# One barrier instead of two between the stages of a decoder step, with semaphores cleared by ranges

## The chip, the cores and the metric

The kernel runs on one core of a Trainium2 chip. The core has five engines with a queue of instructions each: TensorE (PE; its weight loads are shown as PEld), VectorE (DVE), ScalarE (ACT), GpSimd (POOL) and SyncE (SP), which here only issues transfers. Sixteen DMA engines move data between HBM and the on-chip memory. The metric is the device time of one execution in microseconds; the median of several runs counts.

## What is computed

One inference step of a single decoder layer, for a prompt (1 sequence of 1024 tokens) and for samples (8 sequences of 8 new tokens with a cache of 4096 tokens each) that share all weights. Model width 1024, feed-forward width 2816, everything in float32:

```python
h = layer_norm(ALPHA * x + 0.5 * swiglu(x, w_ffn_gate[0], w_ffn_up[0], w_ffn_down[0]), ...)
rq, rk, rv, rg, fq, fk, fv, fl, mq, gl = split(h @ w_in)
ret_out = (silu(rg) * head_norm(retention(rotary(rq), rotary(rk), rv))) @ w_ret_o
fox_out = forgetting_attention(fq, fk, fv, log_sigmoid(fl))   @ w_fox_o    # samples: 32 pages of cache each
mem_out = softmax(mq @ mem_k) @ mem_v                         @ w_mem_o
g = sigmoid(gl + b_gate)
h = layer_norm(ALPHA * h + (g[0] * ret_out + g[1] * fox_out + g[2] * mem_out) @ w_out, ...)
y = layer_norm(ALPHA * h + 0.5 * swiglu(h, w_ffn_gate[1], w_ffn_up[1], w_ffn_down[1]), ...)
```

The outputs are y for both groups and the new keys, values, gates and retention states.

## The kernel before

All 1088 tokens stay on the chip as a tile of 128 rows by 8 x 1092 columns. Each float32 factor of the large products is split into a high part (a cast) and a low part (the remainder), and TensorE adds up three products for each pair of tiles. The feed-forward projections up and gate use a scheme of seven products of half-size blocks.

The program is a sequence of fifteen stages, each a function `phase_...` with one `nc.Block()`: load of the memory, up 0, down 0, norm-in, retention, attention-in, cross-prompt, cross-sample, fox-prompt, mix-bias, sample, out-norm, up 1, down 1, final. Inside a block each of the five engines has a program of its own (`@block.sync`, `@block.gpsimd`, `@block.tensor`, `@block.scalar`, `@block.vector`), with loops over tiles of weights, and all order between engines is by semaphores: an instruction adds to one when it is done, another engine waits for a value. Most semaphores count up from zero within a stage and are made by `g.sem(name)`, which notes them in `self.sems`. A few live through the whole program (those of the class `Weights`, and those that carry transfers from one stage to the next, such as `x_back`, `hid_ok`, `k_ok`); these are made directly and are not in the list.

A block ends with a barrier of its own over all five engines; its instructions bear the line of the `with nc.Block()`, such as 426 for the first stage and 2911 for the sample stage. Behind every block `build_step` calls `g.end_phase()`. There GpSimd sets each of the stage's semaphores to zero (line 235, one instruction each), a second barrier over all engines follows (line 236: a drain and an event on each engine), and the numbers go back to the pool of free semaphores. New ones are taken from the pool's front, and returned ones are put at its end. So numbers come round again within the program.

Some transfers cross a boundary on purpose. The up stages ask for the next stage's first weights, the hidden tiles and the residual (`down_load`, `reload_x`) before they end; the first stage and out-norm store the activations (`store_x`); mix-bias asks for the first keys of the sample stage.

What opens a stage differs. In norm-in (line 1402 on) TensorE waits for two memsets by GpSimd; in cross-prompt (2066 on) for a copy of the queries by GpSimd at line 2081; in the sample stage (2911 on) TensorE turns keys that are already there, while GpSimd clears its ring at line 2971 and issues the transfers of bias rows, gate weights and values. In most others it waits for a transfer or for ScalarE and VectorE, which split the first tiles of weights.

Of the kernel before, what the change touches and what calls it, by code (L numbers as in the profile page):

```python
# [117 lines left out]
class Chain:  # L118


    def __init__(self, sem, base=0):
        self.sem, self.base, self.n = sem, base, 0
# [94 lines left out]
        mm.then_inc(self.done[s], 1)  # L217


class Build:  # L220


    def __init__(self, nc, ctx, io):
        self.nc, self.ctx, self.io = nc, ctx, io
        self.sems = []

    def sem(self, name):

        self.sems.append(self.nc.alloc_semaphore(name))
        return self.sems[-1]  # L230

    def end_phase(self):

        for sem in self.sems:
            self.nc.gpsimd.sem_clear(sem)
        self.nc.all_engine_barrier()  # L236
        for sem in self.sems:
            self.nc.release_semaphore(sem)
        self.sems = []

    def sb(self, ctx, name, shape, dt=F32):
        return ctx.enter_context(self.nc.sbuf_tensor(name, shape, dt))
# [3429 lines left out]
```

## Time and profile before

| | |
|---|---|
| median of 3 runs | 3319.87 us (3319.83 to 3326.34) |
| the profiled execution | 3322.62 us, of it span 3320.6 us |
| TensorE busy | 3082.7 us (93%), granted clock 0.965 of full on average |
| VectorE, ScalarE, GpSimd busy | 38%, 29%, 32% |
| moved by DMA | 362.68 MB, 109 GB/s over the span |

The span goes from the first to the last instruction on the core; about 2 us of an execution lie outside it. Waits, drains, events and clears are not counted as busy time; they appear under the name of an engine's queue, such as ACTq. A granted clock of 1.00 is 2.4 GHz for TensorE, 0.50 is 1.2 GHz.

### The profile page before, as it was taken

To read this page: it belongs to the slowest core of one execution; us is meant where nothing else is said; L and a number is where in the kernel's file an instruction comes from. 1 tells how busy PE (TensorE), PEld (TensorE's weight loads), DVE (VectorE), ACT (ScalarE), POOL (GpSimd) and SP (SyncE) were. 2 spreads that over 40 slices of the span, in tenths; PEclk is the share of its full clock that TensorE was granted. 3 is DMA by queue.
4 is the path that set the end of the run, shared out by engine and by line. 5 is a ranking of instruction groups with operands and counts; after the bars stand their busy time and mean duration, and the time that the engine had idled before them with its cause. 6 is when DMAs were issued, how large, how long until landed. Compare 5 with 4: busy or idle time off the path is not lost. (4 is left out here: it accounts for less than half of the span.)

```text
span 3320.6 us, 60339 instructions
## 1 busy us (share of the span) xinstructions
PE 3082.7 (93%) x22136; PEld 2829.7 (85%) x22136; DVE 1255.3 (38%) x2353; ACT 976.7 (29%) x1953; POOL 1059.0 (32%) x1080
## 2 busy tenths in 40 slices
PE   7999998999998998788999999999895999998997
PEld 6999998998897898555888777777695999998997
DVE  6433333234407332555121033333536333333335
ACT  5333333001201111345100044444245333332002
POOL 0444442333220221022211155555271444442331
PEclk9999999999998999899999999999897999999998
DMA  7222214221102212210211199999442222214212
GB/s 229 79 77 77 77 65 162 71 82 41 42 26 59 58 39 68 95 46 23 62 51 41 46 320 336 326 335 333 129 128 65 78 77 77 77 59 172 98 58 79
DMA packets 289046, 362.68 MB, mean 109 GB/s; under 512 B 19232, under 2 KB 204012, under 8 KB 287604
## 3 DMA queue, kind: packets, MB, share of 16 engines
q1 hardware_dynamic: 264148, 284.99, 26.6%
q0 software_dynamic: 24736, 75.52, 6.6%
q8 instruction: 102, 1.67, 0.2%
q14 instruction: 60, 0.49, 0.0%
HBM read 314.24 MB, written 46.20 MB: 109 GB/s over the span
## 5 line engine op out<-in xcount | busy, mean ns | idle before, releaser
L801 PE MATMUL u_b<-xc_hi_f,u_w_hi 128*128 128x272 f32 x2464 | 717.7, 291 | 35.3 <-DVE br L900 15.0
L801 PE MATMUL u_b<-xc_hi_f,u_w_lo 128*128 128x272 f32 x2464 | 715.7, 290 | 0.0
L801 PE MATMUL u_b<-xc_lo_f,u_w_hi 128*128 128x272 f32 x2464 | 712.2, 289 | 0.0
L801 PEld LDWEIGHTS u_b<-xc_hi_f,u_w_hi 128*128 128x128 f32 x2464 | 466.5, 189 | 36.8 <-issue 36.8
L801 PEld LDWEIGHTS u_b<-xc_lo_f,u_w_hi 128*128 128x128 f32 x2464 | 467.5, 190 | 0.0
L801 PEld LDWEIGHTS u_b<-xc_hi_f,u_w_lo 128*128 128x128 f32 x2464 | 466.4, 189 | 0.0
L770 POOL TENSOR_TENSOR u_w_lo<-br,u_w_hi 128x512 fp32r<-128x512 f32 x231 | 298.5, 1316 | 335.8 <-ACT u_w_hi L822 335.8
L900 DVE TENSOR_TENSOR br<-br,u_b 128x272 f32<-128x272 f32 x440 | 184.2, 435 | 552.4 <-PE u_b L801 545.5
L834 ACT COPY br<-u_b 128x272 f32<-128x272 f32 x352 | 126.5, 386 | 424.5 <-PE u_b L801 423.3
L1082 DVE SCALAR_TENSOR_TENSOR br<-f_acc,br 128x1092 f32 x80 | 103.5, 1294 | 323.6 <-PE f_acc L214 323.6
L2968 POOL DMA_DIRECT2D br<-cache_fox_v x256 | 138.4, 541 | 176.7 <-PE d_ov L3050 141.9
L822 ACT CAST u_w_hi<-br 128x512 fp32r<-128x512 f32 x238 | 148.4, 624 | 93.8 <-PE u_b L801 82.3
L770 POOL TENSOR_TENSOR u_w_lo<-mem,u_w_hi 128x512 fp32r<-128x512 f32 x63 | 81.3, 1305 | 295.3 <-ACT u_w_hi L822 295.3
L3005 PEld LDWEIGHTS d_ktp<-ident_sb,br 128*128 128x128 f32 x1024 | 117.3, 143 | 39.4 <-issue 35.3
L3005 PE MATMUL d_ktp<-ident_sb,br 128*128 128x128 f32 x1024 | 139.6, 280 | 5.5 <-PEq L236 5.0
L170 POOL CAST w_hi_first<-mem 128x512 fp32r<-128x512 f32 (+1 forms) x52 | 40.3, 775 | 303.0 <-issue 110.0
L2708 PE MATMUL mo_acc<-br,mo_raw 128*128 128x364 f32 x384 | 120.0, 469 | 0.0
L214 PE MATMUL f_acc<-h_hi,w_hi_last 128*128 128x364 f32 x480 | 106.2, 329 | 11.3 <-DVE h_lo L1070 11.3
L2708 PEld LDWEIGHTS mo_acc<-br,mo_raw 128*128 128x128 f32 x384 | 72.5, 190 | 40.8
L214 PE MATMUL a_acc<-x_hi,w_hi_att 128*128 128x364 f32 x408 | 95.1, 341 | 12.7 <-DVE w_lo_att L191 12.7
L214 PE MATMUL f_acc<-h_hi,w_lo_last 128*128 128x364 f32 x480 | 106.4, 330 | 0.0
L214 PE MATMUL f_acc<-h_lo,w_hi_last 128*128 128x364 f32 x480 | 106.2, 329 | 0.0
(450 smaller groups left out, 6347.9 us busy)
## 6 DMA issues: line engine op xcount, KB each, us to landing
br<-cache_fox_k SPq DMA_DIRECT2D x256, 256.0 KB, 5.6
br<-cache_fox_v POOLq DMA_DIRECT2D x256, 256.0 KB, 5.5
hid_d<-br SPq DMA_DIRECT2D x44, 544.0 KB, 3.1
mem<-w_ffn_down SPq DMA_DIRECT2D x80, 256.0 KB, 2.9
mem<-w_out SPq DMA_DIRECT2D x24, 512.0 KB, 4.1
mem<-w_ffn_gate SPq DMA_DIRECT2D x11, 1024.0 KB, 5.6
br<-w_ffn_up SPq DMA_DIRECT2D x11, 1024.0 KB, 5.5
br<-w_ffn_gate SPq DMA_DIRECT2D x11, 1024.0 KB, 5.6
```

The source lines that it names most:

```text
L170: self.nc.gpsimd.tensor_copy(hi, raw).then_inc(self.high[s], 1)
L214: mm = self.nc.tensor.matmul(out[:, b, 0:width], w[s][:, k, :], x[:, k, b * width:(b + 1) * width], start=(k == 0 and first), stop=(k == k ...
L770: nc.gpsimd.tensor_tensor(w_lo[:, q], left_factor(g, g.fs, m, q), w_hi[:, q].bitcast(F32), ALU.subtract)\
L801: mm = nc.tensor.matmul(dst, wt[:, q, k, :], src[:, q, k, :], start=(k == 0 and x == 0 and q not in (3, 6)), stop=(k == H - 1 and x == 2), ...
L822: nc.scalar.copy(w_hi[:, q], left_factor(g, g.fs, m, q)).then_inc(high, 1)
L834: nc.scalar.copy(c[to], bank[s][BANK[q]][:, 0:HB]).then_inc(copied, 1)
L900: nc.vector.tensor_tensor(c, c, bank[s][(1, 0, 1, 0, 0)[i]][:, 0:HB], ALU.add).then_inc(out, 1)
L1082: nc.vector.scalar_tensor_tensor(blocks_of(row), acc[s][:, :, 0:TB], 0.5, blocks_of(row), ALU.mult, ALU.add).then_inc(free[s], 1)
L2708: mm = nc.tensor.matmul(acc[1][:, x, 0:TB], raw[i][:, k, :], g.br[:, tiles[i] + k, x * TB:(x + 1) * TB], start=(k == 0), stop=(k == KB - 1))
L2968: pool.dma_start(v_in[:, s, :], io["cache_fox_v"][at[i]].rearrange("t h d -> t (h d)")).then_inc(v_ok[s], 16)
L3005: mm = nc.tensor.transpose(ktp[n % 2][:, c, :], k_in[:, s, c * P:(c + 1) * P], g.ident[:])
```

## The change

`end_phase` no longer has a barrier. Behind the block's own barrier GpSimd sets the semaphores of the ended stage to zero, one instruction for each run of consecutive numbers (`number_ranges`), while the other engines go on into the next stage. The numbers are given back only one `end_phase` later, when the next block's barrier has shown that GpSimd is past the clears; until then they stay in `self.cleared`. So the next stage cannot be given a number that is being cleared. Names get the number of the stage.

```diff
--- before.py
+++ after.py
@@ -217,26 +217,32 @@
         mm.then_inc(self.done[s], 1)
 
 
+def number_ranges(numbers):
+
+    starts = [n for n in numbers if n - 1 not in numbers]
+    stops = [n + 1 for n in numbers if n + 1 not in numbers]
+    return list(zip(starts, stops))
+
+
 class Build:
 
 
     def __init__(self, nc, ctx, io):
         self.nc, self.ctx, self.io = nc, ctx, io
-        self.sems = []
+        self.sems, self.cleared, self.stage = [], [], 0
 
     def sem(self, name):
 
-        self.sems.append(self.nc.alloc_semaphore(name))
+        self.sems.append(self.nc.alloc_semaphore(f"{name}_{self.stage}"))
         return self.sems[-1]
 
     def end_phase(self):
 
-        for sem in self.sems:
-            self.nc.gpsimd.sem_clear(sem)
-        self.nc.all_engine_barrier()
-        for sem in self.sems:
+        for start, stop in number_ranges(sorted(sem.num for sem in self.sems)):
+            self.nc.gpsimd.sem_clear(range(start, stop))
+        for sem in self.cleared:
             self.nc.release_semaphore(sem)
-        self.sems = []
+        self.cleared, self.sems, self.stage = self.sems, [], self.stage + 1
 
     def sb(self, ctx, name, shape, dt=F32):
         return ctx.enter_context(self.nc.sbuf_tensor(name, shape, dt))
```

## Rows read from the trace of the kernel before

**Rows 1.** The page: the span, TensorE's busy time, a queue that loads instructions.

```profile
span 3320.6 us, 60339 instructions
...
PE 3082.7 (93%) x22136; PEld 2829.7 (85%) x22136; DVE 1255.3 (38%) x2353; ACT 976.7 (29%) x1953; POOL 1059.0 (32%) x1080
...
q8 instruction: 102, 1.67, 0.2%
```

**Rows 2.** Busy time of the sample stage: us, each engine, TensorE's clock, DMA share, GB/s.

```profile
1904.60:2364.10 459.50, 442.64 (x4280) 337.84 (x4280) 160.28 (x482) 209.84 (x518) 222.03 (x378) 0.97 0.92 312
```

**Rows 3.** Line 235, all its clears, then at three stage ends: duration, starts.

```profile
L235 POOLq EVENT_SEMAPHORE_RANGE_CLEAR  x275: 37/38/47, 60.8 to 3320.2; - x138
...
L235 POOLq EVENT_SEMAPHORE_RANGE_CLEAR  x8: 38/38/43, 789.6 to 790.0; - x8
...
L235 POOLq EVENT_SEMAPHORE_RANGE_CLEAR  x22: 37/38/42, 1320.2 to 1321.9; - x22
...
L235 POOLq EVENT_SEMAPHORE_RANGE_CLEAR  x45: 37/38/43, 2364.1 to 2367.0; - x45
```

**Rows 4.** The barriers: SyncE's wait in all, then ScalarE's events (from its queue).

```profile
SPq L236 <- PEq L236: 21.5, 15, 3.5
...
L426 ACTq EVENT_SEMAPHORE  x1: 17/17/17, 60.7 to 60.7; - x1
...
L236 ACTq DRAIN  x1: 14/14/14, 60.8 to 60.8; - x1
...
L236 ACTq EVENT_SEMAPHORE  x1: 17/17/17, 62.7 to 62.7; - x1
...
L2911 ACTq EVENT_SEMAPHORE  x1: 17/17/17, 2364.1 to 2364.1; - x1
...
L236 ACTq EVENT_SEMAPHORE  x1: 17/17/17, 2367.7 to 2367.7; - x1
```

**Rows 5.** Timeline at stage starts: start, us, what; in brackets idle time and releaser.

```profile
790.76 0.64 PE L1430 MATMUL r_acc<-h_hi,w_hi_first 128*128 128x364 f32 x1 [5.08 <-POOL eps L1295]
...
1323.30 3.78 PE L2089 MATMUL c_sc<-mem,c_q 128*128 128x256 f32 x8 [6.15 <-POOL c_q L2081]
...
1906.57 1.94 PE L3005 MATMUL d_ktp<-ident_sb,br 128*128 128x128 f32 x8 [5.02 <-PEq L236]
...
3261.24 0.45 PE L1157 MATMUL z_acc<-h_hi,w_hi_last 128*128 128x128 f32 x1 [4.88 <-PEq L236]
```

**Rows 6.** Busy time in three of the gaps: columns as in rows 2.

```profile
60.70:62.70 2.00, 0.00 (x0) 0.00 (x0) 0.00 (x0) 0.00 (x0) 0.00 (x0) 0.50 1.01 366
...
2364.10:2367.70 3.60, 0.00 (x0) 0.00 (x0) 0.00 (x0) 0.00 (x0) 0.00 (x0) 0.50 0.00 0
...
3010.40:3011.80 1.40, 0.00 (x0) 0.00 (x0) 0.00 (x0) 0.00 (x0) 0.00 (x0) 0.50 1.01 225
```

**Rows 7.** Timeline of GpSimd and VectorE behind the boundary at 3010.4.

```profile
3023.92 0.61 POOL L170 CAST w_hi_last<-mem 128x512 fp32r<-128x512 f32 x1 [5.87 <-DMA mem<-w_ffn_down]
...
3029.22 1.29 DVE L1082 SCALAR_TENSOR_TENSOR br<-f_acc,br 128x1092 f32 x1 [4.68 <-PE f_acc L214]
```

**Rows 8.** Busy time and granted clock in slices of 1 us around three restarts.

```profile
789.00:790.00 1.00, 0.00 (x0) 0.00 (x0) 0.00 (x0) 0.00 (x0) 0.29 (x1) 0.82 0.00 0
...
796.00:797.00 1.00, 1.00 (x6) 1.00 (x6) 0.40 (x1) 0.00 (x0) 0.00 (x0) 0.76 0.02 5
...
1905.00:1906.00 1.00, 0.00 (x0) 0.00 (x0) 0.00 (x0) 0.00 (x0) 0.00 (x0) 0.90 0.00 0
...
3260.00:3261.00 1.00, 0.00 (x0) 0.00 (x0) 0.00 (x0) 0.00 (x0) 0.00 (x0) 0.95 0.00 0
...
3274.00:3275.00 1.00, 1.00 (x6) 1.00 (x5) 0.34 (x1) 0.00 (x0) 0.00 (x0) 0.72 0.00 0
```

**Rows 9.** Instruction queues in the first up stage (60.7 to 539.1 us).

```profile
q8 instruction: 6, 0.10, 0.1%
q14 instruction: 6, 0.05, 0.0%
```

## The prediction

> **What bounds the kernel now.** I read the page first: a span of 3320.6 us, in which TensorE is busy 93% of the time; the reader should see that no other engine comes near [rows 1]. The busy time by stage says the same of fourteen of the fifteen stages; only in the sample stage are the DMA engines full as well, at a share of 0.92 over 459.5 us [rows 2]. So a microsecond in which TensorE and the DMA engines both stand still is a microsecond of the end, if nothing in flight was going to hold up the next stage anyway.
>
> Then I read the instructions of the two lines that the diff touches, which give the price directly. At each of 15 stage ends GpSimd clears the stage's semaphores one by one, 275 in all [rows 3], and the other four engines sit in a second barrier until it has done so. The waits of SyncE's queue add up that barrier: 21.5 us in 15 times, the longest 3.5 us [rows 4].
>
> **What is removed, for the four waiting engines.** Today an engine comes free of the block's own barrier (first semaphore event) and may start the next stage only at the event of line 236. ScalarE's pairs show both ends: 60.7 to 62.7 at the first boundary, 2364.1 to 2367.7 after the sample stage, the longest [rows 4]. Read in the same way from 15 such pairs, the distances are 2.0, 1.1, 0.8, 1.3, 1.7, 2.0, 0.9, 1.5, 1.4, 1.9, 3.6, 1.3, 1.4, 0.8 and 1.2 us, together 22.9. The rows round to 0.1; against them 21.5 us of waits plus fifteen starts of about 0.1 us from the first release to the drain (60.7 to 60.8 in the same rows) give 23.0, less the last rounding. I take 22.8 us. The size goes with the clears: 8 of them start within 0.4 us, 22 within 1.7, 45 within 2.9 [rows 3], so 0.06 us each, a little more where the queue pauses, plus some 0.35 us for the drain and the exchange of events.
>
> **What is added.** GpSimd still clears, by ranges. Numbers are taken from the front of the free list and given back at its end, so a stage's numbers stand in one run, with a second one where the list comes round: I count on 16 to 18 clears in place of 275. A range of more than one is in no row. Its lower bound is the 0.06 us of a single one; its upper bound is the present rate for each semaphore, 275 x 0.06 = 16.5 us on GpSimd. I take the lower, because the instruction in the row is already the range clear (with a range of one), and a single one occupies the queue for only 38 ns [rows 3].
>
> The clears now stand ahead of GpSimd's first work in a stage, so I looked for stages in which somebody waits for that work [rows 5]. In norm-in TensorE's first matmul waits for GpSimd's memset of the constant. In cross-prompt it waits for GpSimd's query copy. In the sample stage GpSimd's two memsets and its DMA issues (the bias rows, half-tiles of the gate's weights, values) open the stage that the DMA engines fill. At the end of the program nobody covers the last clears. That is four clears of 0.06 us on the path, 0.25 us. In the other stages the first TensorE work waits for a transfer or for ScalarE and VectorE. By the upper bound the same four places have 8, 22, 20 and 15 semaphores (the counts of clears there), 65 x 0.063 = 4.1 us.
>
> **What might have been hidden behind the gap.** If a transfer that fills the gap ends the next stage's first wait, removing the gap gives nothing. In eleven of the fifteen gaps not one packet moves (the one after the sample stage stands for them, share 0.00). At the other four, 60.7, 539.1, 2510.4 and 3010.4 us, SyncE has already issued transfers, and the share is up to 1.01 [rows 6]. Those four gaps are worth 2.0 + 1.1 + 1.3 + 1.4 = 5.8 us. I followed the worst, 3010.4. There the third down-projection tile lands only at 3023.92, behind the big reload, after GpSimd had waited 5.87 us for it; with 0.6 us of cast and 1.3 of subtraction it is ready at 3025.9. VectorE takes up TensorE's second tile only at 3029.22, so TensorE starts on the third at about 3029. The transfers will end no earlier, TensorE will be 1.4 us earlier, and 3 us of slack take that [rows 7]. At 539.1 the order is the same; at 60.7 and 2510.4 the weights asked for belong to the second pair of TensorE's units, two units of work away. I take nothing off; bound 5.8.
>
> **Code.** No gap holds an instruction packet, so no loading is hidden there. The page counts 102 large ones, 0.2% of 16 engines' span: 0.002 x 3320.6 x 16 / 102 = 1.0 us each [rows 1]. The program gets some 260 instructions shorter on GpSimd and a few tens on the others, so the places where packets fall move. The Trainium skill ("Runtime: NRT & Kernel Launch", Instruction fetch mechanics) says that the next block is fetched while the present one runs, and that only a branch to code that is no longer held stalls. By that rule the moved borders cost nothing, as the empty gaps suggest.
>
> **TensorE's clock.** It is at one of two levels, 1.2 or 2.4 GHz (granted 0.50 or 1.00). TensorE's idle time before three restarts is 5.08, 5.02 and 4.88 us [rows 5]; the clock fell in the 1 us slices with 0.82, 0.90 and 0.95, so 4.0, 4.3 and 4.5 us after TensorE had stopped. Then it stayed low until 796.5 in norm-in (5.7 us of work at half speed, worth 2.9) and until 3274.6 in the final stage (13.3 us, worth 6.7) [rows 8]. Without the gaps the idle times become 4.3, 3.2 and 4.1 us. In norm-in that is no shorter than the 4.0 us after which it fell: I count nothing. In the sample stage the clock should stay up, but the DMA engines bound it, and I count nothing (bound 2.9). In the final stage 4.1 lies below the 4.5 us that it took; the work there is TensorE's alone, and 13.3 us is the longest slow restart of all. I take half of 6.7, 3.3 us; the bounds are 0 and 6.7. The Trainium skill ("TensorE: Matmul & The Clock Gate", Part 1) adds that the gate judges in windows that run free of the kernel, so where the restart falls matters; by it a shift of 22 us can also lengthen a slow restart elsewhere, by as much as another gets shorter.
>
> **The sum.** 22.8 - 0.25 + 3.3 = 25.85 us. Against the profiled execution: span 3320.6 to 3294.7, and with the 2.0 us that lie outside the span 3322.6 to 3296.8. The median of the runs, 3319.87, is 2.8 us below the profiled one, and the difference is the same: 3294.0 us.
>
> **Rivals.** *(a) Only the barriers go, the clock gives nothing back or falls worse elsewhere:* 3319.9 - 22.5 = 3297.4, up to 3301 if one more restart runs 5.7 us at half speed (2.9 lost). For it: the clock fell 4.0 us after one stop. *(b) A range clear costs as much as its members one by one:* GpSimd late by 4.1 us over four places, 3298 with the clock's share, 3301 without. Against it: the name of the instruction; the price of a range is unseen. *(c) The transfers in flight hold the four gaps:* 5.8 us lost, 3300 to 3303. Against it the slack of 3.0 us followed above. *(d) The change doesn't do what it says,* since the block's own barrier makes an engine wait as long as before: but the rows show both barriers one behind the other, and the first is over at 60.7. It would be 3319. *(e) Slower:* a code border now falls inside a long loop, so that each turn fetches again. Price 1.0 us each; to pass +6.6 us it must eat 25.85 too, 32 fetches. The longest loops are those of the two up stages, ten turns each, so both would have to refetch on more than one engine. The first of these stages loads 12 packets in 478 us [rows 9], so none of its loops refetches now.
>
> **How the numbers follow.** Chances: the forecast, with the clock's help somewhere from 1 to 7 us, 0.60 (own range 3290 to 3297); (a) 0.22; (b) 0.06; (c) 0.06; (d) 0.03; (e) 0.01; the last 0.02 for a larger gift of the clock. The range goes from 3288, which takes both 6.7 us in the final stage and the 2.9 of norm-in with little over (3319.9 - 22.5 - 9.6 = 3287.8), to 3301, which takes in (a) and (b). A measurement of this kernel tells about 0.2%, 6.6 us, from no change. All cases but (d) and (e) lie more than 16 us below the old time: faster 0.95, same 0.04, slower 0.01.
>
> **What would show it.** The profile after should have 16 to 18 clears and no drain at that line; about 0.1 us between the block's release and the first work of each stage on all engines; each stage as long as before to 0.5 us. Wrong would be: a clear far above 40 ns, or GpSimd's first work late by more than 0.2 us (b); first waits of the stages at 60.7, 539, 2510 and 3010 that now end on a transfer (c); instruction packets, with idle time put down to issue, in the loops (e); a final stage that still runs over 5 us at 0.50, with the others' slow stretches longer (a).

## The result, and the profile after

The changed kernel takes 3304.88 us (median of 6 runs, 3301.79 to 3310.51), the kernel before 3322.44 us in the 6 runs beside it. The ratio is 0.9945, interval 0.9930 to 0.9959: 17.6 us faster, by the interval 13.6 to 23.3. The direction was forecast; the time was forecast at 3294.0 with 3288 to 3301, and the measured one lies above that range.

The page of the kernel after, with the lines that answer to [rows 1]:

```profile
span 3300.0 us, 59915 instructions
...
PE 3085.3 (93%) x22136; PEld 2832.6 (86%) x22136; DVE 1255.0 (38%) x2353; ACT 976.5 (30%) x1953; POOL 1060.9 (32%) x1080
...
q8 instruction: 102, 1.67, 0.2%
```

The span is 20.6 us shorter, and TensorE, with the same 22136 matmuls, is busy 2.6 us longer. That hints that the clock took something back, but two profiles of one kernel differ by as much (3079.4 and 3082.7 us before), so this row alone does not show it. The instruction queue moved as many packets as before.

Line 242 of the kernel after holds the range clears. All of them, then those at three stage ends (duration, starts), beside [rows 3]:

```profile
L242 POOLq EVENT_SEMAPHORE_RANGE_CLEAR  x16: 68/112/281, 59.3 to 3299.9; - x16
...
L242 POOLq EVENT_SEMAPHORE_RANGE_CLEAR  x1: 68/68/68, 787.2 to 787.2; - x1
...
L242 POOLq EVENT_SEMAPHORE_RANGE_CLEAR  x1: 160/160/160, 1314.8 to 1314.8; - x1
...
L242 POOLq EVENT_SEMAPHORE_RANGE_CLEAR  x1: 281/281/281, 2351.3 to 2351.3; - x1
```

Sixteen clears, as forecast, but not at one price: 68 ns for 8 semaphores, 160 for 22, 281 for 45.

ScalarE's event of the block's own barrier and its first work behind it, at the first boundary and behind the sample stage, beside [rows 4]:

```profile
L432 ACTq EVENT_SEMAPHORE  x1: 17/17/17, 59.2 to 59.2; - x1
...
59.30 1.28 ACT L871 ACT_TABLE_LOAD   x1 [3.42 <-PEq L432]
...
L2917 ACTq EVENT_SEMAPHORE  x1: 17/17/17, 2351.3 to 2351.3; - x1
...
2351.34 1.28 ACT L3479 ACT_TABLE_LOAD   x1 [10.03 <-PEq L2917]
```

Work starts 0.05 to 0.1 us behind the release where it started 2.0 and 3.6 us behind it: the gap is gone. The timeline at the starts of five stages, the last four as in [rows 5]:

```profile
540.65 0.67 PE L214 MATMUL f_acc<-x_hi,w_hi_first 128*128 128x364 f32 x1 [10.40 <-POOL w_lo_first L172]
...
787.69 0.41 PE L1436 MATMUL r_acc<-h_hi,w_hi_first 128*128 128x364 f32 x1 [4.42 <-POOL eps L1301]
...
1315.89 3.78 PE L2095 MATMUL c_sc<-mem,c_q 128*128 128x256 f32 x8 [4.19 <-POOL c_q L2087]
...
1890.88 1.94 PE L3011 MATMUL d_ktp<-ident_sb,br 128*128 128x128 f32 x8 [3.17 <-PEq L2643]
...
3241.00 0.45 PE L1163 MATMUL z_acc<-h_hi,w_hi_last 128*128 128x128 f32 x1 [4.12 <-PEq L996]
```

TensorE's pause in front of each is shorter by about the gap (5.08 to 4.42, 6.15 to 4.19, 5.02 to 3.17, 4.88 to 4.12). Now the stages behind them. The busy-time windows of the sample stage (beside [rows 2]), of its last 17.3 us, and of the final stage:

```profile
1890.80:2351.30 460.50, 442.88 (x4280) 338.10 (x4280) 160.23 (x482) 209.85 (x518) 221.96 (x378) 0.97 0.90 312
...
2334.00:2351.30 17.30, 14.32 (x73) 13.76 (x71) 8.48 (x18) 2.40 (x4) 0.00 (x0) 0.61 0.01 1
...
3240.70:3299.90 59.20, 43.91 (x264) 42.76 (x264) 37.14 (x68) 24.35 (x46) 0.10 (x1) 0.76 0.25 94
```

The sample stage takes 460.5 us, 1.0 more than before. The final stage takes 59.2 us from release to release; before it was 59.1, the gap of 0.8 included. In this pair of profiles neither kept what its gap was worth. The granted clock says why in the final stage. Slices of 1 us of the kernel after, around that restart and the one of the first down stage, beside [rows 8]:

```profile
545.00:546.00 1.00, 1.00 (x5) 1.00 (x5) 0.65 (x1) 1.00 (x2) 0.00 (x0) 0.53 1.10 470
546.00:547.00 1.00, 1.00 (x8) 1.00 (x7) 0.00 (x0) 1.00 (x2) 0.00 (x0) 1.00 0.83 353
...
3236.00:3237.00 1.00, 0.88 (x6) 0.58 (x4) 0.00 (x0) 0.00 (x0) 0.00 (x0) 1.00 0.00 0
...
3239.00:3240.00 1.00, 0.00 (x0) 0.00 (x0) 0.00 (x0) 0.00 (x0) 1.00 (x1) 0.52 0.00 0
...
3256.00:3257.00 1.00, 1.00 (x7) 1.00 (x6) 0.13 (x2) 0.00 (x0) 0.00 (x0) 0.94 0.00 0
```

TensorE stopped at 3236.9 and the clock fell at 3239.0, 2.2 us later, not 4.5 as in the profile before. It came back at 3256.1, 15.1 us after the restart; before it was 13.3. In the first down stage it came back at 545.9, 5.3 us after the restart. The same slices of the kernel before put that at 547.3, 3.4 us after its restart at 543.94:

```profile
546.00:547.00 1.00, 1.00 (x5) 1.00 (x4) 1.00 (x1) 1.00 (x2) 0.56 (x1) 0.50 0.90 383
547.00:548.00 1.00, 1.00 (x7) 1.00 (x6) 1.00 (x2) 1.00 (x2) 0.00 (x0) 0.85 1.06 453
```

So it restarted 3.3 us earlier (2.1 of which is the shift of the whole program) and got its full clock only 1.4 us earlier.

### The profile page after: what moved, and what is told of

It is laid out like the page before. It is cut to its first block and busy times, and to the rows that moved or that the text cites. A ratio compares the mean times of both kernels' runs of the same rounds, so it can differ in the third digit from the quotient of the medians.

```text
span 3300.0 us, 59915 instructions
## 1 busy us (share of the span) xinstructions
PE 3085.3 (93%) x22136; PEld 2832.6 (86%) x22136; DVE 1255.0 (38%) x2353; ACT 976.5 (30%) x1953; POOL 1060.9 (32%) x1080
## 5 line engine op out<-in xcount | busy, mean ns | idle before, releaser
L3011 PEld LDWEIGHTS d_ktp<-ident_sb,br 128*128 128x128 f32 x1024 | 116.4, 142 | 37.5 <-issue 33.3
```

The lines of the kernel that those rows point to most:

```text
L3011: mm = nc.tensor.transpose(ktp[n % 2][:, c, :], k_in[:, s, c * P:(c + 1) * P], g.ident[:])
```

## The experiments

Twelve runs were made in three sets, eight with a new kernel and four with the two kernels again; those of a set share one chip. The kernel before, beside the first set, took 3323.65 us (17 runs, 3316.96 to 3332.72), beside the second 3323.49 (17 runs), beside the third 3321.50 (13 runs). The letters in the expectations are theories. By M each microsecond of barrier is a microsecond of time, and what is missing is chance. By S part of it is given back by what follows: the sample stage that the DMA engines pace, and TensorE's clock. By C, in the third set, what is missing sits in the clock at two places, the end of the sample stage and the start of the final one.

**The two kernels again.** No edit: `e3_after_again` and `e4_before_again` in the first set, and in the third one profiled execution of each.

> The changed kernel once more, for a second profile and more times. Theory M: the sum without any help of the clock, 22.5 us below before, within 3 us; the profile's stages differ from the first profile by the length of slow restarts of TensorE, in both directions. Theory S: again 17 to 18 us below, and the same stages longer by the same amounts (down 0 and 1 by 0.8 to 1.0, up 0 by 1.4, sample by 2.9).

> The kernel before once more, against itself: the ratio shows how far two sets of runs of one kernel lie apart (I expect under 3 us), and its profile shows how much of each stage's length varies by itself. Theory M: slow restarts of TensorE (busy time at the lower clock, 122.7 us in the first profile) vary by 2 to 5 us between two profiles of this one kernel too.

> The changed kernel, one more profile. Theory C: the clock falls again ahead of the last 64 matmuls of the sample stage, and the tail behind the eighth sequence is 17 to 19 us, as in the profiles so far (17.4, 17.5, with the clears last 19.0). Theory M: it stays up in some, tail about 12 us.

> The kernel before, one more profile: the tail behind the eighth sequence is 16.3 us (clock fallen) or 11.9 us (clock kept), as in the two profiles so far; the other stages within 1 us of them.

The kernel after took 3305.26 us (6 runs, ratio 0.9948, 0.9932 to 0.9965), the kernel before 3322.40 (12 runs, ratio 0.9996, 0.9986 to 1.0005): 17.1 us apart, as at first, and 18.4 us against the 17 runs beside the set. The two single executions took 3298.99 and 3323.01. The executions of one kernel lie up to 16 us apart (3316.96 to 3332.72 above), so a single profile can't carry a claim of 2 or 3 us, and I read the stages over all profiles of a kernel. These are medians, from one block release to the next, of three profiles before and four after (`e5` below, which has no measurable difference, is the fourth), worked out from ScalarE's barrier events; the first stage and the program's end are left out:

```
stage             gap removed   before   after   gained
first up              2.0        478.4   477.8     0.6
first down            1.1        250.4   250.1     0.3
norm-in               0.8        201.8   201.6     0.2
retention             1.3         86.8    85.2     1.6
attention             1.7        241.9   241.0     0.9
cross-prompt          2.0         53.9    51.7     2.2
cross-sample          0.9         43.7    42.8     0.9
fox                   1.5        152.4   150.7     1.7
mix                   1.4        332.5   331.0     1.5
sample                1.9        459.5   460.6    -1.1
output                3.6        146.0   141.5     4.5
second up             1.3        500.0   498.8     1.2
second down           1.4        250.2   249.4     0.8
final                 0.8         59.2    59.2     0.0
```

Seven stages keep their gap or a little more. Six keep less: the first up, both down stages, norm-in, attention and final, together 2.8 of 7.8 us. They lack the same amounts in every profile (first up 477.6 to 477.9 us, first down 250.1 to 250.3, final 59.1 to 59.2), as S expects. M had a point too: in all, the work at the lower clock differs by 7.3 us between profiles of the kernel before alone (115.8 and 123.1 us), where 2 to 5 were expected. The sample stage keeps nothing by this table, but its length scatters (456.0 to 461.2 before, 454.2 to 463.9 after). The gains sum to 15.3 us, to 16.4 with the 1.1 us at the program's end, and to 17.5 if the sample stage is counted at zero.

The same profiles give TensorE's idle time up to the last release: 236.6, 239.6 and 237.5 us before, 214.6, 216.7, 217.6 and 215.4 after. It fell by 21.8 on average. Of this 1.1 us lie in the first stage, which has no barrier in front of it; behind the first release it fell by 20.7, with 1.1 at the program's end 21.9. The barriers' sum is 22.8. The stage that falls short of its gap is the sample stage, whose idle time is 16.9 to 18.9 us before and 17.0 to 18.3 after, though its gap is 1.9 us shorter. TensorE's busy time went the other way, 3081.4 to 3084.6 us on average (3.2 more), but it scatters (3079.4 to 3082.7 before, 3081.7 to 3087.1 after).

A quieter reading is the work that TensorE does at the lower clock (the overlap of its matmuls with a granted clock of 0.50). Outside the load and the sample stage, where it is a matter of chance, it is 98.3 to 100.6 us before and 103.1 to 110.0 after, on average 5.8 us more. Work at half speed takes twice its time, so that is worth 2.9 us. By stage, for the six that keep less (medians):

```
stage          at the lower clock    half of the    gap not
               before    after       growth         kept
first up        3.3       5.3        1.0            1.4
first down      3.4       5.3        1.0            0.8
norm-in         5.7       6.8        0.6            0.6
attention       3.4       4.4        0.5            0.8
second down     3.9       5.1        0.6            0.6
final          15.5      17.0        0.7            0.8
```

So most of what these stages lack (4.4 of 5.0 us) is work at the lower clock. Not every place follows: in the second up this work is 11.4 us before and 14.9 after (7.8 to 15.2 and 14.8 to 15.1), and yet the stage keeps its gap.

**Ranges, but the second barrier stays.**

```
         for start, stop in number_ranges(sorted(sem.num for sem in self.sems)):
             self.nc.gpsimd.sem_clear(range(start, stop))
+        self.nc.all_engine_barrier()
```

> The changed kernel with the second barrier put back behind the clears: only the clears are fewer (16 for 275). Theory M (the gain is the time that the four waiting engines lose, nothing else): a boundary then costs its one or two range clears, 0.07 to 0.28 us, and the exchange of events, about 0.35 us; 15 of them about 7.5 us instead of 22.8, so about 15 us faster than before and 7 us slower than the changed kernel. Theory S (going straight into the next stage costs something of its own, some 5 us, because the engines start out of step or TensorE restarts at a worse place): it would lie only 2 to 3 us from the changed kernel.

**Single clears, no second barrier.**

```
-        for start, stop in number_ranges(sorted(sem.num for sem in self.sems)):
-            self.nc.gpsimd.sem_clear(range(start, stop))
+        for sem in self.sems:
+            self.nc.gpsimd.sem_clear(sem)
```

> The changed kernel with its semaphores cleared one by one again, 275 clears, but without the second barrier: only GpSimd is late at each stage's start, by 0.5 to 2.9 us. If the clears ahead of GpSimd's first work lie on the path as I counted (norm-in 8, cross-prompt 22, sample 20, the end 15), it is slower than the changed kernel by 65 x 0.063 - 0.5 = 3.6 us. If GpSimd's lateness matters in more stages (the down projections, whose first weights it splits), 5 to 7 us slower. If it is covered everywhere but at the end, 1 us slower.

The one with the barrier took 3309.47 us (6 runs, 3305.65 to 3312.64), ratio 0.9954 (0.9938 to 0.9969). The one with single clears took 3309.21 (6 runs, 3303.53 to 3315.74), ratio 0.9951 (0.9935 to 0.9968). SyncE's wait at the barrier that came back, from the profile of the first (total us, times, longest):

```profile
SPq L243 <- PEq L243: 5.1, 15, 0.5
```

It is 5.1 us where [rows 4] have 21.5: most of the old barrier was waiting for single clears, and replacing these alone gives about 14 of the 17.6 us. The barrier itself, 0.34 us each, and the single clears without a barrier each leave the kernel some 4 us above the changed one. Their intervals overlap with that of `e3`, so 4 us is the best value and not a certain one. For the barrier it lies between what M and S expect, and decides nothing. For the single clears it is the 3.6 us that were expected of four places, but not quite from those: in the profile the two down stages are 1.0 and 1.1 us longer as well (251.2 and 250.5 us), so GpSimd's lateness seems to count there too when it is that large.

**The clears at the end of the next stage's work.** They are taken out of GpSimd's way at the stage's start.

```
-        for start, stop in number_ranges(sorted(sem.num for sem in self.sems)):
-            self.nc.gpsimd.sem_clear(range(start, stop))
+        self.pending = number_ranges(sorted(sem.num for sem in self.sems))
...
+            def both(pool):
+                body(pool)
+                self.clear_pending()
```

> The changed kernel with the range clears of a stage moved behind GpSimd's own work of the next stage, so that nothing of GpSimd stands behind them. If the clears' 0.07 to 0.28 us matter only where I counted them, it is 0.5 to 0.8 us faster than the changed kernel, which the times can't show; the profile should show GpSimd's first work 0.1 to 0.2 us closer to the block's release, and in the down projections GpSimd's first subtraction again ahead of VectorE's.

3305.80 us (4 runs, 3301.12 to 3307.55), ratio 0.9944 (0.9925 to 0.9962): no difference. In the changed kernel the clear in front had turned the order of two engines in the first down stage, where VectorE and GpSimd start a subtraction at nearly the same time. GpSimd now started 0.04 us behind VectorE (2.38 us long), where it had been first. Timeline of GpSimd in this run, with the order of before:

```profile
538.82 0.61 POOL L170 CAST w_hi_first<-mem 128x512 fp32r<-128x512 f32 x1 [26.21 <-POOLq L748]
539.51 1.27 POOL L172 TENSOR_TENSOR w_lo_first<-mem,w_hi_first 128x512 fp32r<-128x512 f32 x1
...
542.07 0.64 PE L214 MATMUL f_acc<-x_hi,w_hi_first 128*128 128x364 f32 x1 [10.37 <-DVE x_lo L1090]
```

GpSimd's subtraction takes 1.27 us again, TensorE now waits for VectorE's, and it starts 3.7 us behind the stage's release (538.4) in both orders. So what follows a clear that stands in front costs nothing here.

**Four barriers at each boundary.**

```
             self.nc.gpsimd.sem_clear(range(start, stop))
+        for _ in range(4):
+            self.nc.all_engine_barrier()
```

> The changed kernel with four barriers behind the clears of each stage end. It shows whether idle time between stages counts one for one. If it does, the time goes up by the barriers' sum in the trace, some 15 x 1.2 to 1.6 us = 18 to 24 us. If a stage start absorbs a part (the sample stage, which the DMA engines bound, and stages whose first transfers are in flight), it goes up by 3 to 6 us less.

3325.66 us (10 runs, 3319.28 to 3329.21), ratio 1.0008 (0.9997 to 1.0020). SyncE's waits in its profile:

```profile
SPq L244 <- PEq L244: 18.3, 60, 0.8
```

With the drains in between ScalarE's events put four barriers at 1.4 to 2.0 us, some 23 us in 15 places. This is the gap of before, made of another thing and spread evenly, and it gives the time of before: 19.9 us above `e5` of the same set, 20.4 above `e3`, 2.2 above the kernel before beside it. So the gap's length costs, whatever fills it. It stays open why 23 us of even gaps cost some 20 and 22.8 us of uneven ones 17.6; the two intervals don't exclude an equal price. In this run the final stage, where TensorE's pause is 5.5 us against 4.1 after, takes 59.7 us against 59.2. Cross-sample is 49.8 us long in it, against 42.6 to 43.0 after: no barrier explains that, and one profile can't say what does.

**Ten barriers, ahead of the sample stage alone.**

```
+        for _ in range(10 if self.stage == 9 else 0):
+            self.nc.all_engine_barrier()
```

> The changed kernel with ten barriers at one place only, ahead of the sample stage. If the stage gives back a late start, because the DMA engines set its pace and the first keys and values are asked for early enough, the eighth sequence ends no later against the mix-bias block's release than in the changed kernel (443.1 us), and the time hardly rises. If its start counts one for one, the eighth sequence ends later by the barriers' 3 to 4 us and so does the kernel.

3307.61 us (4 runs, 3304.28 to 3308.84), ratio 0.9951 (0.9933 to 0.9969). SyncE's wait, and VectorE's reciprocal that ends the eighth of the stage's eight sequences, of this run (release 1893.2) and then, in a fence of its own, of the changed kernel (release 1890.8):

```profile
SPq L244 <- PEq L244: 2.9, 10, 0.5
...
L3286 DVE RECIPROCAL d_total<-d_total x1: 164/164/164, 2338.2 to 2338.2; 128x1 f32<-128x1 f32 x1
```

```profile
L3284 DVE RECIPROCAL d_total<-d_total x1: 163/163/163, 2333.9 to 2333.9; 128x1 f32<-128x1 f32 x1
```

The eighth sequence ends 445.0 us behind the stage's release against 443.1, although the ten barriers held the start up by 3.7 us (ScalarE's last event of them is at 1896.9). The same row for each sequence gives the lateness: 3.7 us at the first (70.0 against 66.3), then 3.7, 3.9, 3.2, 3.1, 2.7, 2.8, and 1.9 at the eighth; at the stage's end 0.6. Against the mean of the six profiles without a gap (below) it is 3.3 us at the first and 1.9 at the eighth. So in this profile the stage takes in about half of a late start by its eighth sequence. That is a best value, since the eighth sequence scatters by 2.6 us (442.3 to 444.9) among those six. The end itself says little, for the reason given below at `e9`.

In the kernels compared it is the same, the other way round. With the old gap the eighth sequence ends 443.2, 444.1, 445.1 and 442.6 us behind the release (the kernel before three times, and `e10` below), without it 443.1, 443.2, 444.9, 442.4, 442.5 and 442.3 (the kernel after twice, `e5`, the kernel after in `e11`, and `e6` and `e9` below): 443.8 and 443.1 on average. Of a start that is 1.9 us earlier 0.7 is kept and 1.2 isn't, within the same scatter; at the first sequence it is already 0.8 (67.5 and 66.7 on average). TensorE's idle time in the stage, unchanged by the shorter gap, says the same. The share of the DMA engines [rows 2] is what I take for the cause; no run here changed it.

**Matmuls that fill TensorE's pause in front of norm-in and of the final stage.** Sixteen matmuls of constants into a PSUM bank of their own follow the last ones of both down stages; the output is the same.

```
+WARM = 16
...
+        warm = g.ps(ctx, f"f_warm_{layer}", [P, 512])
...
+                for x in range(WARM):
+                    nc.tensor.matmul(warm[:, 0:P], g.ident[:], g.ones[:], start=True, stop=True)
```

> The changed kernel with 16 matmuls of 128 x 128 on constants, into a bank of their own, at the end of TensorE's program in both down stages, so that TensorE works while VectorE and GpSimd end the stage. If the clock's fall in that pause makes the slow restart of the final stage (16.9 us of work at the lower level) and of norm-in (6.8 us), the clock stays up over both boundaries and the kernel is 6 to 10 us faster than the changed one. If the final stage's matmuls are what keeps the clock low, the clock falls some us into the stage all the same and nothing or up to 3 us is gained.

3292.17 us (6 runs, 3283.20 to 3300.16), ratio 0.9903 (0.9885 to 0.9922), 13 us under the changed kernel where 6 to 10 were expected. Timeline of TensorE at the border (the 16 matmuls are 32 entries in the profile), then the window of the final stage:

```profile
3241.76 3.73 PE L1049 MATMUL f_warm<-ones_sb,ident_sb 128*128 128x128 f32 x32
3246.05 0.30 PE L1167 MATMUL z_acc<-h_hi,w_hi_last 128*128 128x128 f32 x1 [0.56 <-PEq L998]
...
3245.80:3297.80 52.00, 37.53 (x264) 36.20 (x264) 37.13 (x68) 24.35 (x46) 0.10 (x1) 0.85 0.27 107
```

The pause is 0.56 us in place of 4.12, the clock is up at the restart, the 264 matmuls take 37.5 us where they took 43.9, and the stage 52.0 instead of 59.2. So the slow stretch of the final stage is real and worth 7 us, and it is the pause that brings it. The down stage is no longer for it (250.1 us, the filling lies beside VectorE's and GpSimd's last work). In norm-in the same filling gave only 0.4 us (201.2). The other 5 us of the 13 can't be read from the one profile, whose execution (3299.99) was among this kernel's slowest (its cross-sample stage took 46.9 us against 42.6 to 43.0), and stay open.

**The same, and six more matmuls in front of the sample stage's last group (`e9`); and both on the kernel before (`e10`).** To the edit of `e6` comes:

```
+                for x in range(6):
+                    nc.tensor.matmul(ktp[0][:, 0, :], g.ident[:], g.ones[:], start=True, stop=True)
```

> The changed kernel with the 16 matmuls on constants at the end of both down stages, and 6 more (128 x 128, into a bank that is no longer read) ahead of the sample stage's last 64 matmuls. Theory C (the missing 5 us sit in the sample stage's last 16 to 19 us, where the clock has fallen in every profile of the changed kernel and stayed up in one of two of the kernel before): the tail behind the eighth sequence drops from 17.4 to about 12 us, and the kernel is 5 us faster than with the down stages' matmuls alone (3292.2), about 3287. Theory M: the tail is chance, some runs gain, the median 1 to 3 us.

> The kernel before with the same added matmuls as the changed one had, so that the two differ by the edit alone while the clock is held up at the three places. Theory C: the distance between them is the mechanical sum less what the sample stage gives back of its late start, 22.5 - 1.9 = 20.6 us, within 3 us. If the distance is again 17 to 18 us, the clock at these places is not where the rest went.

After with both: 3293.78 us (5 runs, 3288.74 to 3296.74), ratio 0.9916 (0.9903 to 0.9930). Before with both: 3310.64 (8 runs, 3308.42 to 3318.07), ratio 0.9967 (0.9955 to 0.9979). They are 16.9 us apart, not 20.6. By the bound that it set itself C falls, since with the places filled in both kernels the distance is the old one; the intervals of the two ratios, which leave the distance open by some 6 us, don't exclude 20.6. The stretch behind the eighth sequence is a matter of chance in both kernels, 11.8 us when the clock stays up and 16 to 19 when it falls (16.3, 11.9 and 16.1 in three profiles before, 17.4, 17.5, 19.0 and 11.8 in four after). Here is the window of `e11`, beside the 17.30 us of the changed kernel above, with the same 73 matmuls:

```profile
2335.60:2347.40 11.80, 8.87 (x73) 8.35 (x71) 8.54 (x18) 2.41 (x4) 0.00 (x0) 1.00 0.01 2
```

In `e9` and `e10` it is 11.8 us, and yet `e9` is no faster than `e6` in the medians. Why, and whether the long form comes oftener after the change, stays open.

The pair shows one thing more. Here are the windows of the final stage, of `e10` and then, in a fence of its own, of `e9`:

```profile
3252.80:3305.70 52.90, 36.79 (x264) 35.61 (x264) 37.14 (x68) 24.36 (x46) 0.10 (x1) 0.86 0.29 105
```

```profile
3233.50:3285.60 52.10, 36.41 (x264) 35.40 (x264) 37.15 (x68) 24.36 (x46) 0.10 (x1) 0.88 0.28 106
```

With the clock up at the restart in both, the stage keeps the 0.8 us of its gap. The sample stage of the pair, both with the short form, keeps 0.4 of its 1.9 us (454.5 and 454.1). Norm-in keeps nothing (200.8 and 201.1): its clock too is up at the restart, but falls later in the stage, over 3.4 us of work in `e10` and 5.9 in `e9`.

## Why the prediction was right in its sign and too large

**The barriers' sum was right.** 22.8 us were to go. The gaps, read from pairs of events, are gone at all fifteen boundaries, and TensorE's idle time behind the first release fell by 21.9 with the end. `e7` put a gap of the same size back and got the old time back: the cause of the gain is shown, not argued.

**Nothing that was said to be hidden came up.** The transfers in flight, rival (c), didn't hold their four stages by 5.8 us. The first up and the down stages kept less than their gaps, but TensorE's first matmul in the first down stage starts 3.7 us behind the stage's start, as before (from the end of the gap, 540.2, to 543.94). What these stages lack is for the most part work at the lower clock. No loop fetched again, 102 packets in both, and rival (e) is out. (d) is out by the result.

**The clears in front: wrong price, small effect.** I took 0.06 us whatever the range. The rows give 68, 160 and 281 ns for 8, 22 and 45, roughly 20 ns and 6 ns for each semaphore. That is a tenth of the present 63 ns for each, which rival (b) had. On the four places it makes 0.48 us (68, 160, 139 and 112 ns) where I counted 0.25, and `e5`, which moves them away, shows no difference.

**The step that failed is the clock.** "In the final stage 4.1 lies below the 4.5 us that it took ... I take half of 6.7, 3.3 us." That time is not a constant to be undercut. Before the final stage the clock fell 4.5, 2.7 and 5.0 us behind TensorE's stop in three profiles before, and 2.1 to 2.2 in the four after (and 5.3 in `e1`). I had it from one profile. The 6.7 us are real (`e6` gets 7), but the change doesn't reach them.

The second half of the same step counted nothing at the other restarts. There the change costs. This table is from slices of 0.5 us, in us; the first column of each pair is from restart to full clock, the second from TensorE's stop to full clock:

```
restart of     before, 3 profiles              after, 4 profiles
first up       3.0 to 3.2    11.0 to 11.6      5.1 to 5.9     11.3 to 11.8
first down     3.3 to 4.5    14.5 to 15.7      5.2 to 5.6     15.6 to 16.0
attention      3.3 to 3.7    16.0 to 16.3      4.2 to 4.5     15.5 to 16.1
second down    3.1 to 6.0    14.4 to 17.3      4.9 to 5.2     14.9 to 15.2
final         13.3 to 14.9   18.2 to 19.8     15.0 to 15.2    19.2 to 19.3
```

At these five restarts the full clock comes at much the same distance from the stop, whether TensorE starts again early or late. An earlier restart so does its extra work at half speed and by that keeps at most half of the gap. TensorE's busy time grew by 3.2 us over the span, and its work at the lower clock outside load and sample by 5.8, worth 2.9. That is what the clock took, in place of the 3.3 us that I let it give. Other restarts don't follow this. At cross-prompt's start the return came 15.2 to 15.4 us behind the stop before and 12.3 to 12.6 after, at the output stage's 13.3 to 14.9 and 8.6 to 9.8, and there the whole gap or more was kept. At the sample stage's it came at 9.8 to 11.1 before and 6.5 to 6.7 in three profiles after, but at 18.4 in the fourth (`e11`), where the clock fell 1.5 us into the stage. It is a reading of five places and not a rule. Why the return should hang on the stop stays open. The prediction had drawn on the Trainium skill ("TensorE: Matmul & The Clock Gate", Part 1), which says that the gate's window runs free and doesn't reset when a kernel starts. From it the prediction worked out that a shift of the restart can lengthen slow stretches elsewhere. The lengthened stretches of this table are in line with that, though they don't show the window. It was given no term in the sum, only a rival.

**A term that was missing: the sample stage.** Its gap of 1.9 us was counted in full, although [rows 2] were read as DMA engines that are full as well. Of it 1.2 us were lost again by the eighth sequence, as a best value, and `e8` and the idle time of the stage point the same way.

**The new sum:** 22.8 of barriers, less 1.2 in the sample stage, less 3.2 for the clock, gives 18.4 us; measured were 17.6, and 17.1 or 18.4 in the first set, with an interval of 13.6 to 23.3 for the first. That the sum agrees so well is in part luck, since its last two terms scatter by a microsecond or more. Of the 7.5 us between it and the forecast of 25.85, 6.5 are the clock term (from +3.3 to -3.2) and 1.2 the sample stage, less the 0.25 for the clears. The time itself was missed by 10.9 us (3304.88 against 3294.0): 8.3 are the gain that was too large, and 2.6 are the base, since the three runs of before that the forecast started from have a median of 3319.87 and the six have 3322.44. Rival (a), 3297.4 to 3301, had the right mechanism but room for only one restart that falls worse.

## What to carry to other kernels

When a pause in front of a stage gets shorter, count the whole of it only where TensorE's clock stays up on both sides and the stage isn't paced by the DMA engines; behind a restart at the lower clock half of it or more may be lost (5.0 of 7.8 us here), and one profile is no ground for a clock term of either sign. Clear semaphores by ranges first, which gave 14 of the 17.6 us, and look at the barrier second. If a slow restart is worth something, fill TensorE's pause with matmuls on constants: sixteen of them at two places gave 13 us more here, of which the trace shows 7 in one stage, and that kernel, at 3292.17 us, is 31 us under the kernel before.

## What the runs showed of the hardware

- The clear of a range grows with it: 68, 160, 182 and 281 ns for 8, 22, 26 and 45 semaphores, against 38 ns for one, which repeats only every 63 ns (22 of them within 1.7 us, 45 within 2.9). One barrier over the engines with nothing to wait for takes 0.34 us of SyncE's waiting (5.1 us in 15).
- The lower clock of the final stage lasted 14.5 to 15.5 us behind a pause of 4.1 to 4.2 us (the four profiles after, `e2` and `e8`), 14.5 behind one of 4.5 (`e1`), 13.3 to 14.9 behind 4.9 and 13.6 behind 5.5 (`e7`). From the stop to the full clock it is 18.2 to 19.8 us each time.
- The clock fell between 2.0 and 5.3 us behind TensorE's stop in front of one and the same stage, the final one (eleven profiles).
- GpSimd's subtraction over 128x512 took 1.27 us when it began just ahead of VectorE's and 2.38 us when it began 0.04 us behind it; TensorE started no later either way.
